# Norms, gates, residuals and combine moved from separate stages into the dense blocks, token tile by token tile

**Profiler page.** One profiled execution on the slowest core, in us unless ns is written; L12 is line 12 of the kernel. 1 busy time (PEld: TensorE's weight loads), 2 busy tenths in 40 slices (PEclk: granted clock), 3 DMA queues, 4 the chain that ended last, 5 costly groups with the idle time before them and its releaser, 6 DMA issues. The chain is left out here.

```text
span 2512.9 us, 24641 instructions
## 1 busy us (share of the span) xinstructions
PE 2013.5 (80%) x9349; PEld 1299.6 (52%) x9349; DVE 937.3 (37%) x2066; ACT 434.4 (17%) x794; POOL 139.2 (6%) x169
## 2 busy tenths in 40 slices
PE   2999785999966378778778817999999957999795
PEld 2454444988834244444444404444444425888684
DVE  5789432455541201101101133022232245666435
ACT  1011131000001011111111111122535003233221
POOL 0111001111000100000000010000000000000000
PEclk9999776777887589999999857999999977999897
DMA  8786300500011399999999942110110232333111
GB/s 288 240 296 218 80 2 18 113 1 1 1 67 37 122 388 389 404 400 389 400 396 400 364 145 107 68 67 34 67 67 34 67 84 68 84 84 101 67 51 50
DMA packets 151037, 393.14 MB, mean 156 GB/s; under 512 B 20627, under 2 KB 74349, under 8 KB 142125
## 3 DMA queue, kind: packets, MB, share of 16 engines
q1 hardware_dynamic: 130429, 327.83, 36.5%
q0 software_dynamic: 15088, 55.32, 6.6%
q10 hardware_dynamic: 5440, 8.92, 1.0%
HBM read 370.79 MB, written 21.26 MB: 156 GB/s over the span
## 5 line engine op out<-in xcount | busy, mean ns | idle before, releaser
L1619 PE MATMUL psum<-ring,ex_XT 128*64 128x256 f32 x2176 | 289.3, 426 | 118.1 <-DMA ring<-in_expert_w 116.3
L1619 PEld LDWEIGHTS psum<-ring,ex_XT 128*64 128x64 f32 x2176 | 185.0, 153 | 214.6 <-issue 128.3
L1910 PE MATMUL psum<-HT,ring 128*128 128x512 f32 x512 | 231.9, 609 | 0.0
L1910 PEld LDWEIGHTS psum<-HT,ring 128*128 128x128 f32 x512 | 98.7, 196 | 126.4 <-issue 126.1
L584 PE MATMUL psum<-HT,ring 128*128 128x512 f32 x352 | 163.1, 605 | 1.1 <-PEq L461 1.1
L1701 DVE TENSOR_TENSOR ex_hidden<-ex_silu,psum 128x256 f32<-128x256 f32 x34 | 14.3, 421 | 393.2 <-PE psum L1619 380.0
L192 PE MATMUL psum<-HT_hi,up_w_hi 128*128 128x512 f32 x352 | 140.3, 399 | 11.0 <-DVE up_w_lo L184 11.0
L1630 PE MATMUL psum<-ring,ex_hiddenT 128*64 128x512 f32 x544 | 126.6, 608 | 19.0 <-DMA ring<-in_expert_w 19.0
L193 PE MATMUL psum<-HT_lo,up_w_hi 128*128 128x512 f32 x352 | 140.1, 398 | 0.0
L194 PE MATMUL psum<-HT_hi,up_w_lo 128*128 128x512 f32 x352 | 140.0, 398 | 0.0
L339 DVE SCALAR_TENSOR_TENSOR mod_acc<-mod_weights,cols,mod_acc 128x256 f32<-128x256 f32 x224 | 108.6, 485 | 8.0
(11 more groups left out here) (359 smaller groups left out, 2951.9 us busy)
## 6 DMA issues: line engine op xcount, KB each, us to landing
ring<-in_expert_w SPq DMA_DIRECT2D x102, 2048.0 KB, 13.0
ring<-in_w_in SPq DMA_DIRECT2D x17, 2048.0 KB, 10.0
mod_weights<-in_w_ada POOLq DMA_DIRECT2D x26, 1024.0 KB, 5.9
ring<-in_w_up SPq DMA_DIRECT2D x44, 512.0 KB, 6.3
OG<-in_w_ada POOLq DMA_DIRECT2D x14, 1024.0 KB, 5.8
ring<-in_w_down SPq DMA_DIRECT2D x5, 2048.0 KB, 7.8
expert_rows<-ex_out ACTq DMA_DIRECT2D x68, 128.0 KB, 7.2
ring<-in_w_out SPq DMA_DIRECT2D x4, 2048.0 KB, 8.0
```

Source lines behind the costliest of these rows:

```text
L1619: mm = pe.matmul(bank[g * BLK:(g + 1) * BLK, :], XT[:, k, :], up_w[m][:, k, g * HW:(g + 1) * HW], start=(k == 0), stop=(k == KD - 1))
L1910: mm = pe.matmul(bank, slot[:, k, cols(c % 4)], self.HT[:, k, :], start=(k == 0), stop=(k == KD - 1))
```

**Starting point.**

- time, median of 3 (range): 2508.85 us (2503.26 to 2511.89)
- time of the profiled execution, its span: 2514.7 us, 2512.9 us
- TensorE (PE) busy: 2013.5 us, 80% of the span
- VectorE (DVE) busy: 937.3 us, 37%
- ScalarE (ACT) busy: 434.4 us, 17%
- granted TensorE clock, mean: 0.881 of full speed

**Task.**

```python
# first block
mod = silu(c) @ w_ada + b_ada                        # six vectors of 1024: shifts, scales, gates
hmix = rmsnorm(x, norm_mix_w) * (1 + scale1) + shift1
proj = hmix @ w_in                                   # conv, neighbourhood attention, gated delta net -> y
mixed = y @ w_out
x = x + gate1 * mixed
hffn = rmsnorm(x, norm_ffn_w) * (1 + scale2) + shift2
x = x + gate2 * hier_moe(hffn)                       # top 2 of 32 experts, each row weighted by its gate
x = rmsnorm(x, final_norm_w)
# second block
h = layer_norm(x) * (1 + sc1) + sh1
merged = sigmoid(ga) * (fox(h) @ w_br_fox) + sigmoid(gc) * (chunk_band(h) @ w_br_chunk)
x = layer_norm(alpha * x + (1 + g1) * (merged @ w_out_2), ln1_g, ln1_b)
h = layer_norm(x) * (1 + sc2) + sh2
a, val = split(causal_conv(h @ w_up))
x = layer_norm(alpha * x + (1 + g2) * ((silu(a) * val) @ w_down), ln2_g, ln2_b)
```

**Patch.** Nothing of the arithmetic is left out. Four kinds of separate stage go: gate, scale, norm, row norm. Their work is done elsewhere.

- `stage_mod_first` also norms X for the first block. ScalarE takes the sums of squares and the root, makes the normed rows and keeps the transposes unscaled in HT; scale and shift are applied in place once the modulation vectors are there.
- `stage_out_norm` is used twice, for w_out and w_out_2. The dense product runs token tile by token tile, both halves of the columns of one tile, and VectorE and ScalarE do residual, statistics, norms and fill of one tile while TensorE works on the next. The gate's matmuls run between the first two groups. Both weight slots come free only in the last tile, where before the first one came free halfway. In the second use (`ln`, `split`) it also applies the affine layer norm and makes the two rounded parts of the input of `stage_up`.
- `stage_combine_norm` fetches the expert rows of all tiles at once into 8 buffers (before, 4), and does combine, final norm and the next block's layer norm tile by tile.
- `stage_down_norm` runs the last part of the contraction token tile by token tile, with residual, layer norm and store following each tile.
- HT and the two split parts are placed from the other end of SBUF.

```diff
@@ -364,166 +364,83 @@
     def stage_mod_first(self):
...
                 @block.vector
                 def _(dve):
...
+                    for j in range(MGROUP):
+                        self.mod_accumulate(dve, j)
+                        if j == MGROUP - 4:
+                            dve.wait_ge(rooted, 1)
+                            dve.reciprocal(std[:, 1, :], std[:, 1, :]).then_inc(inverted, 1)
+                    self.mod_keep(dve, 0)
+                    dve.wait_ge(self.m_kept, 1)
+                    link(dve.tensor_scalar(scale, self.mod[:, KD:2 * KD], 1.0, None, ALU.add))
+                    link(dve.tensor_tensor(scale, scale, self.cols1[:, R_NMIX:R_NFFN], ALU.mult))
+                    dve.sem_inc(scaled, 1)
+                    dve.wait_ge(raw_kept, KD)
+                    for k in range(0, KD, 2):
+                        dve.tensor_scalar(self.HT[:, k, :], self.HT[:, k, :], scale[:, k:k + 1], shift[:, k:k + 1],
+                                          ALU.mult, ALU.add)
...
+                    for j in range(MGROUP):
+                        if j == MGROUP - 1:
+                            pe.wait_ge(normed, TT)
+                            for k in range(KD):
+                                if k == KD - 1:
+                                    pe.wait_ge(raw_kept, 1)
+                                for t in range(TT):
+                                    tr = pe.transpose(turn_bank(k)[:, t * P:(t + 1) * P], XN[:, t, k * P:(k + 1) * P],
+                                                      self.cst(C_IDENT))
+                                tr.then_inc(turned, 1)
+                        for c in range(MCOLS // P):
+                            self.mod_turn(pe, j, c)
...
+                    act.wait_ge(self.x_loaded, 16)
...
+                    for t in range(TT):
+                        act.activation(junk[:, :], self.X[:, t, :], ACT.Square, accum_out=std[:, 0, t:t + 1]) \
+                           .then_inc(squared, 1)
+                        act.wait_ge(squared, t + 1)
+                    act.activation(std[:, 1, :], std[:, 0, :], ACT.Sqrt, scale=1.0 / D, bias=eps_col[:, :]) \
+                       .then_inc(rooted, 1)
+                    act.wait_ge(inverted, 1)
+                    for t in range(TT):
+                        act.activation(XN[:, t, :], self.X[:, t, :], ACT.Copy, scale=std[:, 1, t:t + 1]) \
+                           .then_inc(normed, 1)
+                    for k in range(KD):
+                        act.wait_ge(turned, k + 1)
+                        act.activation(self.HT[:, k, :], turn_bank(k), ACT.Copy).then_inc(raw_kept, 1)
+                    act.wait_ge(scaled, 1)
+                    act.wait_ge(raw_kept, KD)
                     for k in range(1, KD, 2):
...
+                        act.activation(self.HT[:, k, :], self.HT[:, k, :], ACT.Identity, scale=scale[:, k:k + 1],
+                                       bias=shift[:, k:k + 1])
@@ -1309,40 +1226,208 @@
...
-    def stage_residual(self, tag, YT, alpha=1.0):
+    def stage_out_norm(self, tag, YT, gate_at, gate_plus, alpha, eps, modulate, ln=None, save_rows=None, split=None):
...
+            base = W.begin([(summed, 2 * TT - 1 + n) for n in range(2)])
...
+                    if save_rows is not None:
+                        for t in range(TT):
+                            sp.wait_ge(normed, 2 * t + 2)
+                            self.nstored += 16
+                            sp.dma_start(save_rows[t * P:(t + 1) * P, :], xn(t)).then_inc(self.stored, 16)
+                        sp.wait_ge(self.stored, self.nstored)
...
+                    def dense(t, n):
+                        if t == 0:
+                            W.wait(pe, base + n)
+                        if t >= 2:
+                            pe.wait_ge(added, 2 * (t - 2) + n + 1)
                         slot = W.slot(base + n).rearrange("p (k c) -> p k c", k=KD)
...
+                        for k in range(KD):
+                            mm = pe.matmul(dense_bank(t, n), YT[:, k, cols(t)], slot[:, k, :],
+                                           start=(k == 0), stop=(k == KD - 1))
+                        mm.then_inc(summed, 1)
+                    def turn(t):
+                        pe.wait_ge(normed, 2 * t + 2)
+                        if t == 1:
+                            pe.wait_ge(gate_kept, 2)
+                        if t >= 2:
+                            pe.wait_ge(filled_dve, t - 1)
+                            pe.wait_ge(filled_act, t - 1)
+                        for k in range(KD):
+                            tr = pe.transpose(turn_bank(t, k), xn(t)[:, k * P:(k + 1) * P], self.cst(C_IDENT))
+                        tr.then_inc(turned, 1)
+                    dense(0, 0)
+                    for k in range(KD):
+                        pe.wait_ge(diag_ready, k + 1)
+                        pe.matmul(self.psum[:, 6 + k // 4, (k % 4) * P:(k % 4 + 1) * P], self.cst(C_ONES),
+                                  diag[:, k, :], start=True, stop=True).then_inc(gate_summed, 1)
+                    dense(0, 1)
+                    for t in range(1, TT):
+                        dense(t, 0)
+                        dense(t, 1)
+                        turn(t - 1)
+                    turn(TT - 1)
...
+                    def stats(t, which):
+                        for n in range(2):
+                            dve.bn_stats(bn[:, t, which, n, :], self.X[:, t, half(n)]).then_inc(squared, 1)
+                        dve.wait_ge(squared, 4 * t + 2 * which + 2)
+                        dve.bn_aggr(mu[:, t, which, :], bn[:, t, which, :, :].rearrange("p h s -> p (h s)")) \
+                           .then_inc(aggregated, 1)
...
+                    for t in range(TT):
+                        x = self.X[:, t, :]
+                        for n in range(2):
+                            dve.wait_ge(summed, 2 * t + n + 1)
+                            link(dve.tensor_tensor(tmp[:, n, :], dense_bank(t, n), self.gate[:, half(n)], ALU.mult))
+                            ins = dve.scalar_tensor_tensor(x[:, half(n)], x[:, half(n)], alpha, tmp[:, n, :],
+                                                           ALU.mult, ALU.add)
+                            ins.then_inc(added, 1)
+                        dve.wait_ge(added, 2 * t + 2)
+                        if ln:
+                            stats(t, 0)
+                            if t:
+                                fill(t - 1)
+                            dve.wait_ge(rooted, t + 1)
+                            link(dve.reciprocal(std[:, t, 0:1], std[:, t, 0:1]))
+                            link(dve.scalar_tensor_tensor(x, x, mu[:, t, 0, 0:1], GB[:, 0, :], ALU.subtract, ALU.mult))
+                            link(dve.scalar_tensor_tensor(x, x, std[:, t, 0:1], GB[:, 1, :], ALU.mult, ALU.add))
+                            stats(t, 1)
+                            if t:
+                                rest_lo(t - 1)
+                        elif t:
+                            fill(t - 1)
+                        dve.wait_ge(rooted2, t + 1)
+                        link(dve.reciprocal(std[:, t, 1:2], std[:, t, 1:2]))
+                        if t >= XN.shape[1]:
+                            dve.wait_ge(turned, t - XN.shape[1] + 1)
+                        for n in range(2):
+                            if ln:
+                                dve.tensor_scalar(xn(t)[:, half(n)], x[:, half(n)], mu[:, t, 1, 0:1], std[:, t, 1:2],
+                                                  ALU.subtract, ALU.mult).then_inc(normed, 1)
+                            else:
+                                dve.tensor_scalar(xn(t)[:, half(n)], x[:, half(n)], std[:, t, 1:2], None, ALU.mult) \
+                                   .then_inc(normed, 1)
+                    fill(TT - 1)
+                    rest_lo(TT - 1)
@@ -1721,76 +1806,166 @@
...
-    def stage_combine(self, R):
+    def stage_combine_norm(self, R):
...
                 def _(pool):
                     for t in range(TT):
+                        for k in range(2):
+                            pool.indirect_dma_start(YG[:, 2 * t + k, :], None, R.ys, bass.IndirectOffsetOnAxis(
+                                R.dest[:, k, t:t + 1].bitcast(U32), 0)).then_inc(fetched[2 * t + k], 16)
...
+                    def weigh(t):
+                        act.wait_ge(fetched[2 * t], 16)
+                        act.activation(YG[:, 2 * t, :], YG[:, 2 * t, :], ACT.Copy, scale=R.gates[:, 0, t:t + 1]) \
+                           .then_inc(weighted, 1)
...
+                    weigh(0)
+                    weigh(1)
...
+                    for t in range(TT + 2):
+                        if t < TT:
+                            root_rms(t)
+                        if 1 <= t <= TT:
+                            root_ln(t - 1)
+                        if t >= 2:
+                            fill(t - 2)
+                        if t + 2 < TT:
```

(170 more changed lines are left out.)

385 lines of the change are left out of this document (224 added, 161 removed).

**After the run.** Change in run time: -3.0%.

The changed kernel takes 2435.06 us (median of 4, 2429.3 to 2443.01), against 2510.37 us for the kernel before beside it. The ratio is 0.9701 with a 95% interval of 0.9659 to 0.9744, so it is 75 us faster, between 64 and 86. The profiled execution took 2443.01 us, the slowest of its four; its span is 2441.0 us.

What follows compares the result with a forecast made beforehand. TensorE was taken to bound the kernel where it has work, standing still between dense stages while VectorE runs in series; savings of 31, 19, 14, 18, 8 and 6 us sum to 96, giving 2412 us, between 2385 and 2445.

Steps and rivals of the forecast that it cites:

- the second output projection: From its last product to the next stage's first, 54 us before; only the last tile's chain stays exposed, saving 31 us.
- 26 us of open tail: Behind the second output projection: last tile's chain, some 18 us, then block change and first split of weights, 8 us.
- 8 us for the gate stage: Around the second output projection: the separate gate stage goes, 8 us, counted in the 31 us saved there.
- 5 us for transposes among the products: Around the second output projection: 5 us of transposes move among the products, counted in the 31 us saved there.
- the first output projection: Where 11.9 us of TensorE waiting stand beside the gate stage: saves about 18 us.
- The combine: Gate stage to last fill, 64 us, becomes 45: four tiles of 8.3, 7 until first rows, 5 of tail; saves 19.
- the strongest way to end slower: Ring weights requested with expert rows, slots free later, costlier chains across engines per tile: 2525 us; chance of slower 0.03.
- The first norm: At the first norm, where TensorE waits 10.8 us and then transposes: saves about 14 us.
- The end: Last norm, started 24.5 us before the span's end: now bound by VectorE's 7.2 us a tile, TensorE 4.8; saves 8.
- the last gate stage: At the end of the kernel: the last gate stage gives 6 us more.
- a few us more through shorter pauses of TensorE: Whole kernel: shorter pauses of TensorE may give a few more us through the clock, beyond the sum of 96 us.

**Why the prediction held, and where its sum was off.**

The prediction was 2412 us with a range of 2385 to 2445; 2435 lies in it, in the upper half. Its mechanism was that TensorE stands still between dense stages while VectorE works alone, and that work done by token tile beside the products leaves only one tile's chain in the open.

**Main cause, and it was forecast.** The largest gain is around the second output projection: from the last product of the branches to the first of the up projection 121.0 us became 86.4. A kernel with the same merged block and the same fused operations, in which VectorE does the residuals as the products come but all norms after them, took 2468.72 us (0.9818 of the kernel before, the changed kernel 0.9701, so 29 us more) and 117.5 us for this stretch. So 31.1 of the 34.6 us come from running the norms of one tile behind the products of the next, and 3.5 net from the merging. Put alone into the kernel before, this block made it 36 us faster (26 to 45), nearly half of the whole change. Working one tile while the next is multiplied pays here because TensorE needs 14 to 15 us for a tile and VectorE 13.0 in a row; the first hides the second.

**The terms of that stretch were off, in both directions.** The prediction took 26 us of open tail, 8 us for the gate stage and 5 us for transposes among the products. The tail, from the last product of the output projection to the first of the up projection, was 54.4 us and is 22.0, about 14 for the last tile's chain where 18 were forecast, and 8.1 behind it as forecast. The gate stage had cost 5.3 us of the way from the branches to the products (9.5 to 4.3), and the products' block grew by 3.1 us (57.0 to 60.1). Net 34.6 where 31 were forecast.

**The step that failed: the first output projection, 18 us forecast, 10.6 measured** (8.8 to 13.9 in the other kernels with this block, against 94.8 before). The gate stage there cost 5.0 us, from its first operation to the first product, not 8. The rest of the gap was priced as if all of it could go. The rows show that it could not. Before, then after:

```profile
772.77 0.69 DVE L1343 TENSOR_TENSOR mix_out_tmp<-psum,gate 128x512 f32<-128x512 f32 x1 [5.45 <-PE psum L1331]
...
793.39 0.38 SPq L1380 DMA_DIRECT2D router_w<-in_router_group_w  x1
...
802.81 1.07 PE L1400 MATMUL psum<-router_w,HT 128*128 128x36 f32 x4 [12.94 <-DMA router_b<-in_router_expert_b]
```

```profile
763.53 0.69 DVE L1400 TENSOR_TENSOR mix_out_tmp<-psum,gate 128x512 f32<-128x512 f32 x1 [5.45 <-PE psum L1283]
...
772.20 0.38 SPq L1465 DMA_DIRECT2D router_w<-in_router_group_w  x1
...
782.63 0.64 PE L1485 MATMUL psum<-router_w,HT 128*128 128x36 f32 x2 [13.31 <-DMA router_b<-in_router_expert_b]
```

30.0 us from the last product to the router's first became 19.1, and about 10 us of either (9.4 and 10.4) are the router's own loads, which start with its block and which no norm order shortens. The transposes and gate products inside the block take back 5 us more (55 us of products became 60).

**The combine, 19 us forecast, 16.2 measured, and 21 us (14 to 29) for the kernel before with this block alone.** From the gate's first operation to the last fill 45 us were forecast, four tiles of 8.3 us of VectorE, 7 us until the first rows and 5 us of tail; it took 47. The four tiles hold (8.3 us of vector operations each), and the tail came out shorter. But VectorE's first operation on rows, which came 6.7 us after the first request before, came after 10.8, most of it because 4 MB of weights are requested together with the rows. With the weights held back until all rows had arrived, it was 7.4, and the way from the experts to the branches 49.1 us in place of 52.7. The Trainium skill, on the page "DMA: Bandwidth & Descriptors", section "Issuing engines are not separate DMA queues", says that transfers started by different engines end up on the same 16 DMA engines and interleave. By that rule the rows had to slow down when another engine asked for weights, and these two runs agree. The prediction had named weights requested together with the rows as part of the strongest way to end slower; the price is 3.6 us.

**The first norm, 14 us forecast, 12.5 measured. The end, 8 forecast, 6.4 measured**, and the last gate stage, 6 forecast, gave 2.3 between the stages. What still stands in that gap is the rounding of the first weights and inputs of the down projection: it took 6.5 us behind the gate stage, and with the gate's operations in the same block on VectorE the two together take 9.3, where they took 11.6. At the end VectorE is the limit, at 6.8 us a tile, while TensorE takes 3.1. The new order also gave back 2.9 us inside the down projection (121.4 to 122.8 us in four kernels with the old order, 125.7 to 127.2 in four with the new). There the last part needs both halves of the split weights before its first product. TensorE waits 2.5 us for them, and its next six products start every 0.43 us in place of 0.23.

**What no term held.** The up projection, with the same products at the same full clock, became 4.1 us shorter. The kernel before with only the transposed input and its two rounded parts placed from the other end of SBUF shows the same gain, 244.3 us against 248.9. These 4.1 us came with the change and not by its mechanism.

**Sum.** Forecast were 96 us. The touched stretches give 83.9 in the two profiles (12.5, 10.6, 16.2, 34.6, 4.1, 2.3, -2.9 and 6.4, each rounded), and the times say 75, between 64 and 86. The profiles lose 12.0 us in stages whose code the change leaves alone. Most of that is not shown to be its effect: the experts lasted 597.8 to 607.0 us in eight profiles, and the changed kernel and three variants that are the same up to the experts' end took 607.0, 601.7, 597.8 and 600.8 us for them; three kernels that are the same up to w_out took 648.5, 638.6 and 638.3 us from the first projection to there. But 3 to 4 us of it appear in every profile that has the new blocks: the first part of the branches took 41.3 us in the three kernels with the old combine and 43.4 to 43.5 in the five with the new one, and the first projection up to the last modulation product 213.0 to 213.3 us with the old first norm and 214.7 to 215.3 with the new. With these taken off, the touched stretches give some 80 us, inside the 64 to 86.

**The clock.** The prediction hoped for a few us more through shorter pauses of TensorE. Locally the opposite happened. Ahead of the branches the transposes now come eight at a time with pauses between them, where 32 came in one go, and the branches start at a granted clock of 0.50 where they started at 0.63 (first 5.6 us, 27 products in place of 33). Ahead of the first projection TensorE now waits 3.9 us where it waited 1.1, and the projection starts at 0.83 instead of 1.00 (first 10 us, 20 products in place of 24). These are the 3 to 4 us just named; that the pauses are their cause is read from the profiles, and no run tried it alone. Over the whole kernel the granted clock was 0.880 to 0.902 in the changed kernel's four executions (mean 0.889) and 0.872 to 0.888 in nine of the kernel before (mean 0.879). What this rise is worth in time was not measured. In the block of the second output projection the granted clock is 0.98 while the products run (1952.90 to 2012.90) and 0.60 in the 22 us behind them. After the 11.01 us pause eight transposes take 1.97 us at a granted 0.50, where eight take 1.04 us in the stream of products at 1.00; those are the two levels of 1.2 and 2.4 GHz. The Trainium skill, "TensorE: Matmul & The Clock Gate", Part 1, puts an idle engine at 1.2 GHz and a busy one at 2.4. By that rule a shorter pause still ends in a restart at the lower level. The trace agrees: the time from the last product to the up projection shrank from 54 to 22 us, and its first product takes 0.80 us as it took 0.79 before.

**What to carry to other kernels.**

Where a chain of row operations stands between two dense stages, compare its vector time for one tile with the product time for one tile; if the products are longer, all tiles but one can be hidden by ordering the products by token tile, and this order, not the merging of blocks, is what pays (31.1 of 34.6 us here). Price a gap by the events that will still stand in it, such as loads that the next block starts itself, and not by its length. Look at the granted clock where the next dense stage starts: it was 0.50 here behind transposes with pauses between them and 0.63 behind transposes in one go. Before explaining a difference of half a per cent in a stage that was not touched, look at how that stage varies between kernels that have it in common: part of it was spread here (597.8 to 607.0 us for the experts), and part followed the change in every profile (2 us at the start of the branches).

**What the runs showed of the hardware that was not expected.**

Where the operands lie in SBUF changed the pace of float32 products at the full granted clock: one in 232.6 ns with the split parts at one end, one in 228.1 ns with HT and the parts at the other, and the up projection of 1056 products took 248.9 and 244.3 us. With HT alone at the other end (the kernel before with only the combine block exchanged) the up projection took 249.1 us, so moving HT is not enough. The split parts remain, and with them the split weights, which are allocated after them and move too; which of these matters, and why, was not tried.
